# Three weight-slot queues, a new order of stages, and LayerNorm on VectorE alone in a hybrid encoder layer

### What is the reference?

```python
h = x @ w_in[l]     # 1024 -> 8192 columns
u, v, q, f_pre, i_in, og, g_a, g_b = jnp.split(h, splits, axis=-1)
y_a = sgu_mixer(gelu(u), gelu(v), ...)      # u * (W_s LN(v) + b) in blocks of 128 positions
y_b = hgrn2_mixer(q, f_pre, i_in, og, ...)  # recurrence over chunks of 64, 8 heads, 128x128 state
merged = sigmoid(g_a) * (y_a @ w_branch[l, 0]) + sigmoid(g_b) * (y_b @ w_branch[l, 1])
x = layer_norm(ALPHA * x + merged @ w_out[l], ln1_g[l], ln1_b[l])
ffn = conv_ffn(x, ffn_w_up[l], ffn_conv_w[l], ffn_conv_b[l], ffn_w_down[l])  # width 2816
ple = sigmoid(x @ ple_w_gate[l]) * (p[l] @ ple_w_proj[l])
x = layer_norm(ALPHA * x + ffn + ple, ln2_g[l], ln2_b[l])
```

### What was edited?

The slot pools become three: two slots for HGRN, three for merge, three for the channel mixer and PLE. Each pair of heads of `h_stage` gets its own start key, relative to the tile's period: -85, -25, 15 and 80, so that the first two pairs of the next tile have keys inside the merge stage of this one. The scheduler takes as ready whatever could start within 0.2 us (0.6 us on ScalarE) of the earliest, and its model of DMA bandwidth is raised. In `b_stage`, all four blocks of the PLE gate are computed ahead of the four of the down projection. In LayerNorm the mean is subtracted from the eight chunks on VectorE, straight out of PSUM, and each is then multiplied by the reciprocal deviation; GpSimd has no part in it. The affine of the residual after the first LayerNorm follows in a loop of its own, with later keys. Some temporaries of HGRN use other buffers, and the bf16 rotation shrinks from four to two.

```diff
--- before.py
+++ after.py
@@ -20,12 +20,14 @@
 SLOT = 2048
-NSLOT_A = 3
-NSLOT_B = 4
+NSLOT_H = 2
+NSLOT_R = 3
+NSLOT_B = 3
 PERIOD = 310.0
-SPAN_H = 205.0
-SPAN_B = 195.0
-LAG_B = 10.0
+H_KEY = (-85.0, -25.0, 15.0, 80.0)
+H_SPAN = 40.0
+B_KEY, B_SPAN = 0.0, 170.0
+R_KEY, R_SPAN = 172.0, 135.0
 GBATCH = 4
@@ -280,7 +282,7 @@
                 for st, op in ready:
-                    if st <= lo + 1e-9:
+                    if st <= (lo + 0.6 if e == "act" else lo + 0.2):
                         k = op.key
@@ -303,7 +305,7 @@
                 b = max(dma_free, st + 1.0)
-                dma_free = b + op.nbytes / 230000.0
+                dma_free = b + op.nbytes / 320000.0
                 end = dma_free + 1.2
@@ -414,8 +416,8 @@
         TB_ = Rot([(t32b[:, i, :], Buf(f"t32b_{i}")) for i in range(6)])
-        tbf = sb("tbf", [128, 4, TT], BF16)
-        SBFR = Rot([(tbf[:, i, :], Buf(f"tbf{i}")) for i in range(4)])
+        tbf = sb("tbf", [128, 2, TT], BF16)
+        SBFR = Rot([(tbf[:, i, :], Buf(f"tbf{i}")) for i in range(2)])
         acc = sb("acc", [128, 2, TT], F32)
@@ -454,9 +456,10 @@
         epst = sb("epst", [128, 3], F32)
-        wsl = [sb(f"wsl{i}", [128, SLOT], BF16) for i in range(NSLOT_A + NSLOT_B)]
-        WA = Pool("wsa", wsl[:NSLOT_A], False)
-        WB = Pool("wsb", wsl[NSLOT_A:], False)
+        wsl = [sb(f"wsl{i}", [128, SLOT], BF16) for i in range(NSLOT_H + NSLOT_R + NSLOT_B)]
+        WH = Pool("wsh", wsl[:NSLOT_H], False)
+        WR = Pool("wsr", wsl[NSLOT_H:NSLOT_H + NSLOT_R], False)
+        WB = Pool("wsb", wsl[NSLOT_H + NSLOT_R:], False)
         nsl = {id(w): i for i, w in enumerate(wsl)}
@@ -578,12 +581,13 @@
 
-        def h_stage(t):
+        def h_stage(t, b0):
             xbf, XB = xbfs[t % 2], XBs[t % 2]
             for p in range(4):
-                wf = wload(WA, f"win3_{p}", w_in[12 + p], SLOT, t)
+                setk(b0 + H_KEY[p], H_SPAN / 19.0)
+                wf = wload(WH, f"win3_{p}", w_in[12 + p], SLOT, t)
                 pf = [proj(wf, s, xbf, XB) for s in range(2)]
-                wi = wload(WA, f"win4_{p}", w_in[16 + p], SLOT, t)
+                wi = wload(WH, f"win4_{p}", w_in[16 + p], SLOT, t)
                 for s in range(2):
@@ -612,15 +616,15 @@
                         out=itm[:, ip, 2 * tp:2 * tp + 2, :], in_=v.ap[:].rearrange("p (a c) -> p a c", c=256), func=AF.Copy))
-                wq = wload(WA, f"win2_{p}", w_in[8 + p], SLOT, t)
+                wq = wload(WH, f"win2_{p}", w_in[8 + p], SLOT, t)
                 for s in range(2):
...
                     v = proj(wq, s, xbf, XB)
-                    th, TH = TA_.next()
+                    th, TH = FT[s][3]
                     fw.act([v], [TH], lambda e, v=v, th=th: e.activation(out=th, in_=v.ap[:], func=AF.Tanh, scale=0.5), tset="G")
...
                         out=q2, in0=th, scalar=1.0, in1=v.ap[:], op0=ALU.add, op1=ALU.mult), n=560)
-                wg = wload(WA, f"win5_{p}", w_in[20 + p], SLOT, t)
+                wg = wload(WH, f"win5_{p}", w_in[20 + p], SLOT, t)
                 for s in range(2):
...
@@ -720,12 +724,12 @@
             fw.act([LRS], [LRS], lambda e: e.activation(out=rs, in_=rs, func=AF.Exp, scale=-0.5), tset="L")
-            fw.dve([mb, LRS], [LNM], lambda e, mb=mb: e.scalar_tensor_tensor(
-                out=nm, in0=mb.ap[:], scalar=-1.0, in1=rs, op0=ALU.mult, op1=ALU.mult), n=560)
+            for dj in range(KC):
+                fw.dve([R[dj], mb], [R[dj]], lambda e, dj=dj, mb=mb: e.tensor_tensor(
+                    out=resid[:, dj, :], in0=resid[:, dj, :], in1=mb.ap[:], op=ALU.subtract))
 
...
             fw.dve([R[dj], LRS], [R[dj]], lambda e: e.tensor_tensor(out=resid[:, dj, :], in0=resid[:, dj, :], in1=lnt[:, 0, :], op=ALU.mult))
-            fw.pool([R[dj], LNM], [R[dj]], lambda e: e.tensor_tensor(out=resid[:, dj, :], in0=resid[:, dj, :], in1=lnt[:, 1, :], op=ALU.add), 1.65)
 
...
@@ -827,6 +831,8 @@
                     bias=cs("ln1b", dj, 1), scale=cs("ln1g", dj, 1)), ptrs=2)
+            fw.key += 14.0
+            for dj in range(KC):
                 fw.dve([R[dj], LB], [R[dj]], lambda e, dj=dj: e.tensor_scalar(
@@ -868,7 +874,6 @@
                 sp_ = wload(WB, f"wpg{dp}", w_pg[dp], SLOT, t)
-                t1s = []
                 for j in range(2):
@@ -882,6 +887,7 @@
                         out=resid[:, dj, :], in0=th, scalar=0.5, in1=resid[:, dj, :], op0=ALU.mult, op1=ALU.add), n=560)
+            for dp in range(4):
                 parts = []
@@ -910,27 +916,23 @@
 
-        PE_H, PE_R, PE_B = 76.0, 110.0, 134.0
-
-        def at(key, rate):
+        def setk(key, rate):
             fw.key = key
...
 
-        at(0.0, SPAN_H / PE_H)
-        h_stage(0)
-        at(SPAN_H, (PERIOD - SPAN_H) / PE_R)
+        h_stage(0, 0.0)
+        setk(R_KEY, R_SPAN / 110.0)
         r_stage(0)
...
             if t + 1 < NT:
-                at(b0 - 60.0, 0.0)
+                setk(b0 - 110.0, 0.0)
                 load_x(t + 1)
-                at(b0, SPAN_H / PE_H)
-                h_stage(t + 1)
-            at(b0 + LAG_B, SPAN_B / PE_B)
+                h_stage(t + 1, b0)
+            setk(b0 + B_KEY, B_SPAN / 134.0)
             b_stage(t)
             if t + 1 < NT:
-                at(b0 + SPAN_H, (PERIOD - SPAN_H) / PE_R)
+                setk(b0 + R_KEY, R_SPAN / 110.0)
                 r_stage(t + 1)
```

More of the change, by code:

```diff
@@ L696, in h_stage @@
                     fw.pe(ITM[ip] + [AT_, SBH, Q2], [vo], fo, 86, 12)
-                    sq, SQ = SBFR.next()
+                    sq, SQ = at, AT_
                     fw.act([vo], [SQ], lambda e, vo=vo, sq=sq: e.activation(out=sq, in_=vo.ap[:], func=AF.Square))
@@ L744, in r_stage @@
             for cbk in range(4):
-                wv = wload(WA, f"win1_{cbk}", w_in[4 + cbk], SLOT, t)
+                wv = wload(WR, f"win1_{cbk}", w_in[4 + cbk], SLOT, t)
                 for tp in range(2):
@@ L761, in r_stage @@
             for cbk in range(4):
-                wu = wload(WA, f"win0_{cbk}", w_in[cbk], SLOT, t)
+                wu = wload(WR, f"win0_{cbk}", w_in[cbk], SLOT, t)
                 for j in range(2):
@@ L792, in r_stage @@
                 for (gi, wname, wsrc, rhs, RB) in ((6, "wa", w_a, ya, YA), (7, "wb", w_b, yb, YB)):
-                    wg = wload(WA, f"win{gi}_{dp}", w_in[gi * 4 + dp], SLOT, t)
+                    wg = wload(WR, f"win{gi}_{dp}", w_in[gi * 4 + dp], SLOT, t)
                     ths = []
@@ L799, in r_stage @@
                         ths.append((th, TH))
-                    wm = wload(WA, f"{wname}{dp}", wsrc[dp], SLOT, t)
+                    wm = wload(WR, f"{wname}{dp}", wsrc[dp], SLOT, t)
                     for j in range(2):
@@ L816, in r_stage @@
             for dp in range(4):
-                wo = wload(WA, f"wo{dp}", w_o[dp], SLOT, t)
+                wo = wload(WR, f"wo{dp}", w_o[dp], SLOT, t)
                 for j in range(2):
```

### What does the profiler show before the change?

How to read it: one execution, slowest core, us unless ns; L and a number is a source line. 1 busy time by engine, 2 the same in 40 slices (tenths; PEclk the granted TensorE clock), 3 DMA queues, 4 the chain that set the end, 5 groups by cost and what they waited for, 6 DMA issues and landing times.

```text
span 2897.0 us, 44025 instructions; the slowest of 8 cores (2887.6 to 2897.0 us)
## 1 busy us (share of the span) xinstructions
PE 2480.1 (86%) x13411; PEld 1263.4 (44%) x13666; DVE 1794.3 (62%) x2931; ACT 1617.4 (56%) x2401; POOL 366.9 (13%) x598
## 2 busy tenths in 40 slices
PE   2776898887998979989899879989799888998695
PEld 1442444433454434544455334544345444454242
DVE  3552785346766487655865567664876558655654
ACT  2640696225865178543876358651785438663442
POOL 1001211111102021010100111020210101001201
PEclk8799899999999999999999999999999999999898
DMA  9789497953346424464345534464244643445242
GB/s 188 174 176 195 127 200 185 224 173 110 131 141 192 144 96 147 135 189 138 109 138 158 175 109 131 141 194 141 96 147 134 190 138 109 138 144 177 67 150 93
DMA packets 119750, 430.53 MB, mean 149 GB/s; under 512 B 13280, under 2 KB 13408, under 8 KB 119520
## 3 DMA queue, kind: packets, MB, share of 16 engines
q1 hardware_dynamic: 103968, 373.95, 38.9%
q0 software_dynamic: 15552, 53.75, 12.3%
HBM read 422.13 MB, written 59.24 MB: 166 GB/s over the span
## 4 chain that ended last, share of the span: by engine, by line
PE 65%; DVE 9%; issue 9%; ACT 8%; DMA 8%; POOL 1%; DVEq 0%; ACTq 0%; POOLq 0%; SPq 0%; another core or an unknown queue 0%
PE pg L572 56%; DVE sb_resid L727 3%; PE pg L609 3%; DMA sb_wsl<-w_in 3%; PE pg L754 2%; DMA scr_win<-sb_wsl 1%; DMA sb_wsl<-w_pg 1%; DMA scr_wpg<-sb_wsl 1%; DVE sb_vn L776 1%; DVE sb_resid L830 1%; PE pd L662 1%; PE pg L878 1%; DVE sb_ft L596 1%; ACT sb_xbf L827 1%; PE pg L781 1%
## 5 line engine op out<-in xcount | busy, mean ns | idle before, releaser
L572 PE MATMUL pg<-sb_xbf,sb_wsl 128*128 128x512 bf16 x6244 | 1464.2, 388 | 150.7 <-DVE sb_resid L830 49.5
L572 PEld LDWEIGHTS pg<-sb_xbf,sb_wsl 128*128 128x128 bf16 x6400 | 626.6, 100 | 895.4 <-issue 214.4
L728 POOL TENSOR_TENSOR sb_resid<-sb_resid,sb_lnt 128x512 f32<-128x512 f32 x128 | 204.9, 1631 | 989.6 <-DVE sb_resid L727 989.6
L572 PE MATMUL pg<-sb_arena,sb_wsl 128*128 128x512 bf16 x1377 | 317.7, 379 | 1.8
L804 DVE SCALAR_TENSOR_TENSOR sb_t32a<-sb_t32a,pg 128x512 f32<-128x512 f32 x96 | 66.0, 688 | 307.2 <-PE pg L572 307.2
L798 ACT ACTIVATE sb_t32a<-pg 128x512 f32<-128x512 f32 x96 | 57.3, 597 | 332.6 <-PE pg L572 331.0
L572 PEld LDWEIGHTS pg<-sb_arena,sb_wsl 128*128 128x128 bf16 x1408 | 135.3, 98 | 153.7 <-issue 1.3
L856 DVE SCALAR_TENSOR_TENSOR sb_t32b<-sb_gs,sb_cst,sb_t32b 128x512 f32<-128x512 f32 x176 | 130.9, 748 | 83.2 <-ACT sb_t32b L854 81.8
L727 DVE TENSOR_TENSOR sb_resid<-sb_resid,sb_lnt 128x512 f32<-128x512 f32 x128 | 179.7, 1468 | 0.0
L867 DVE TENSOR_TENSOR sb_arena<-pg,sb_t32b 128x512 bf16<-128x512 f32 x176 | 121.1, 689 | 75.4 <-PE pg L572 72.3
L609 PE MATMUL pg<-sb_wsl,sb_xbf 128*128 128x256 bf16 x1024 | 136.1, 293 | 27.7 <-ACT sb_ft L590 23.1
(11 more groups left out here) (151 smaller groups left out, 3270.9 us busy)
## 6 DMA issues: line engine op xcount, KB each, us to landing
sb_wsl<-scr_win SPq DMA_DIRECT2D x224, 512.0 KB, 3.5
sb_wsl<-scr_wug SPq DMA_DIRECT2D x77, 512.0 KB, 4.2
sb_wsl<-scr_wuv SPq DMA_DIRECT2D x77, 512.0 KB, 3.8
sb_wsl<-scr_wdn SPq DMA_DIRECT2D x56, 512.0 KB, 3.6
sb_resid<-xT SPq DMA_DIRECT2D x32, 512.0 KB, 5.6
sb_wsl<-w_in POOLq DMA_DIRECT2D x32, 512.0 KB, 8.1
scr_win<-sb_wsl SPq DMA_DIRECT2D x32, 512.0 KB, 6.8
outT<-sb_resid SPq DMA_DIRECT2D x32, 512.0 KB, 4.1
```

Source lines behind the costliest of these rows:

```text
L572: last = e.matmul(out, lhsT=slot[:, k * 256 + j * 128:k * 256 + (j + 1) * 128], rhs=rhs3[:, k0 + k, :], start=(k0 + k == 0), stop=(k0 + k ...
L728: fw.pool([R[dj], LNM], [R[dj]], lambda e: e.tensor_tensor(out=resid[:, dj, :], in0=resid[:, dj, :], in1=lnt[:, 1, :], op=ALU.add), 1.65)
```

### What were the times without the change?

| | before |
|---|---|
| median of 3 runs | 2899.77 us (2898.42 to 2901.63) |
| profiled execution | 2898.58 us, span 2897.0 us (slowest core) |
| TensorE busy | 2480.1 us (86%) |
| VectorE busy | 1794.3 us (62%) |
| ScalarE busy | 1617.4 us (56%) |
| GpSimd busy | 366.9 us (13%) |
| granted TensorE clock, mean | 0.942 to 0.947 |
| chain that ended last | PE 65%, DVE 9%, issue 9%, ACT 8%, DMA 8% |

### What did the forecast say?

TensorE was taken to bound the middle of the kernel. 70 us from its waits and 5 us from the last tile's LayerNorm, 0 for the PLE gate: 2900 - 75 = 2825 us, range 2755 to 2900.

### Did it help?

Change in run time: -4.2%.

The change made the kernel faster: 2779 us (2775.5 to 2780.8; executions in which one die ran at a lower clock are left out here and below, so that some times rest on two), a ratio of 0.958 to the kernel before, interval 0.956 to 0.960. That is 4.2%, some 120 us, where 75 us were forecast.

A forecast was written before the change was run, and what follows sets the result against it.

The forecast's parts named there:

- HGRN's slots and keys: Merge stage: the next tile's first two head pairs, with own slots and keys, fill about half of TensorE's named waits: 70 us.
- 5 to LayerNorm: Last tile, where nothing covers LayerNorm: subtract and multiply, 11.0 us, replace multiply and GpSimd add, 13.5 us; 5 us added.
- the waits already counted: TensorE's named idle waits, 135.4 us in all; LayerNorm's shortening was said to lie mostly in them.
- those three waits: TensorE's waits: normalised gate value 66.1 us, first LayerNorm's affine 49.5 us, its bf16 output 19.8 us.
- 135 us of named waits: TensorE's idle time for gate value, first LayerNorm's affine and bf16 output, 135.4 us; about half to be filled.
- the gate value's wait: TensorE's wait for the normalised gate value: 66.1 us in 8 times.
- the wait for the affine: TensorE's wait behind the first LayerNorm's affine: 49.5 us in 7 times.
- I count nothing for the start: Early, 60 to 215 us, DMA share reaches 0.81; weight traffic there is unchanged, so no gain counted.
- The PLE gate's place: Moving the PLE gate changes order only: 0.
- The loss that the other side rested on: FFN's three slots for four: 0.4 us idle at each of 304 loads loses 122 us, 2947 us; chance of slower 0.14.

### Why the time came inside the range, but not by the sum

The main cause of the outcome is LayerNorm's new arithmetic, together with a schedule that can use it. Put into the old kernel alone it gave some 50 us (2849 us); taken alone out of the changed one it cost some 85 us (2863 us), of a gain of 120. All the rest of the change, without it, gained some 36 us, so about 35 us come only from the two together.

That the time fell inside the range is in part luck. Of the 75 us forecast, 70 were put down to HGRN's slots and keys and 5 to LayerNorm: the first was too much (all of the change but LayerNorm brought 36), the second far too little, and the two errors went opposite ways.

**LayerNorm was counted at 5 us for the last tile and nothing elsewhere: this term failed.** The durations that the prediction read were right: it put multiply and add at 13.5 us and subtract and multiply at 11.0, and behind the last LayerNorm, where nothing covers it, they took 13.7 and 10.3. There the chain from the variance to the last output fell from 18.8 to 12.1 us, and the end of the program moved 11.9 us closer to that LayerNorm. What failed is the step that all else "lies mostly in the waits already counted", whose closing it put down to HGRN's slots. In the old kernel the new LayerNorm alone took those three waits from 135.4 to 76.6 us and gained some 50, so there they were LayerNorm's to close. In the changed kernel they were at 29.6 us with the old LayerNorm, and the new one gained some 85 more, 8.6 us in each tile's period; all of TensorE's waits went from 331.3 to 265.4 us.

Two things make up the gain. First, before the change the GpSimd add not only followed the multiply, it also slowed it: 1468 ns for 686, over 128 of them 100 us, on the chain of waits (3% of 2897 us is 87 us, and the page showed it). With both operations on VectorE but the mean still last, the ratio was 0.974, for 0.988 with the add on GpSimd. Second, the subtracts can start before the deviation is known: moving the mean ahead, which also saves the shifted mean, brought the ratio from 0.974 to 0.958. The split is rough, as the times of the version with the mean last on VectorE scatter from 2807.7 to 2833.8 us; by the period the first step is worth 6.2 us and the second 2.5.

**HGRN's own slots and keys were to fill half of 135 us of named waits, 70 us: the waits closed, but the time did not follow.** In the whole change the three fell from 135.4 to 20.3 us. But with all of the change except the new LayerNorm they were already down to 29.6 us, and the kernel gained only some 36 us, as all of TensorE's waits fell by no more than 45.7 (377.0 to 331.3). With HGRN's temporaries back in the shared rotations the gate value's wait was 1.0 us and the kernel took as long as before the change, with waits for DMA at 130.1 us for 51.9. And the slots and temporaries alone, in the old kernel, made it 0.7% slower. On top of the new LayerNorm they are worth some 12 us (ratio 0.983 to 0.979).

**The keys, which the prediction named beside the slots, are worth about half a per cent, if anything:** with the old keys and the rest of the change the kernel took 2782 us, although the wait for the affine then was 64.4 us for 14.1. The scheduler takes what is ready, so what may be ready counts for more: with one slot queue for HGRN and merge it took 2912 and 2918 us, with the shared temporaries it was at a ratio of 1.000. Each of these two, with everything else in place, undoes the whole gain. Neither is a clean price of sharing: one queue was tried with the new keys only, and the shared bf16 rotation had two buffers where the kernel before had four. The prediction did not speak of the temporaries.

**"I count nothing for the start" came out as a sum, not in its reason.** The weight traffic there was the same as the prediction had it (a DMA share of 0.87 up to the first LayerNorm, before and after). Against the kernel before, that LayerNorm comes 9.7 us later and the third tile's 24.7 us earlier, where two periods of 10.3 us less would give 20.6. But the start does move with the parts: slots and temporaries alone brought the first LayerNorm 21.9 us later (338.9 for 317.0). A version without the new modelled DMA bandwidth, the place of the PLE gate, the late affine and the new keys was, in the profiled executions, 46 us behind one that lacked only the new keys, and all of it arose before the third tile's first LayerNorm (1036.4 against 988.7 us). Which of the first three does it is not settled; 26 us come before the stretch that the PLE gate or the affine could touch, which speaks for the bandwidth figure. The PLE gate's place, counted at 0, was not tried by itself.

**The wider test for ready operations was not in the sum.** It took 76 loads of ScalarE's tables out, 97 us of that engine, and 5.8 us out of the period; but the third tile came 16.0 us later, and some 15 us of the time are left.

**The loss that the other side rested on did not come:** with three slots for the channel mixer TensorE works 297 of 310 us in the steady state (1670 to 1980 us), for 277 before. Its waits for weights of that stage are 13.6 us in the first tile (w_up, w_dn and w_pg: 5.7 + 4.8 + 3.1) and 0.5 us in all later ones. The fourth slot was not put back alone.

So the parts don't add up: LayerNorm alone gains some 50 us, slots and temporaries alone lose 18, both together gain 61, the wider test brings some 15 more, and the rest of the change some 40, most of it at the start.

### What carries over to other kernels?

When a pass runs as a pair on two engines, compare each operation's mean with a like operation elsewhere on the page: 1468 ns beside 683 ns was the price of the neighbour, and the chain of waits had it at 3%. A wait that is listed by name is not a sum to be earned: ask what TensorE would wait for next, and look at the sum of all its waits and at the period of a tile, by one marker per tile, instead. In this list-scheduled program the slots and buffers decided more than the priorities did; how much of that is sharing and how much their number stays open.

### What did the hardware show beside the forecast?

VectorE is slowed while GpSimd works on the residual, and not only in the multiply. All instances of the multiply (L727, now L732), the affine (L830, now L836) and HGRN's scan (L596, now L600), min/median/max in ns, before:

```profile
L727 DVE TENSOR_TENSOR sb_resid<-sb_resid,sb_lnt x128: 679/1748/1766, 321.7 to 2883.8; 128x512 f32<-128x512 f32 x128
```

```profile
L830 DVE TENSOR_SCALAR sb_resid<-sb_resid,sb_lbc x64: 515/536/1486, 329.6 to 2733.1; 128x512 f32<-128x512 f32 x64
```

```profile
L596 DVE TENSOR_TENSOR_SCAN sb_ft<-sb_msk,sb_ft x64: 1201/1218/2279, 37.3 to 2545.1; 128x512 f32<-128x512 bf16 x64
```

and after:

```profile
L732 DVE TENSOR_TENSOR sb_resid<-sb_resid,sb_lnt x128: 680/686/693, 331.2 to 2774.4; 128x512 f32<-128x512 f32 x128
```

```profile
L836 DVE TENSOR_SCALAR sb_resid<-sb_resid,sb_lbc x64: 532/543/549, 338.4 to 2625.2; 128x512 f32<-128x512 f32 x64
```

```profile
L600 DVE TENSOR_TENSOR_SCAN sb_ft<-sb_msk,sb_ft x64: 1197/1224/1227, 35.8 to 2406.4; 128x512 f32<-128x512 bf16 x64
```

Each of the seven long scans before (2.27 to 2.28 us) overlaps a LayerNorm add on GpSimd by 1.2 us, and no other scan overlaps one; the changed kernel with the add back on GpSimd has no scan beside an add, and its longest is 1226 ns. Once GpSimd has no part in LayerNorm, the longest multiply goes from 1766 to 693 ns, the longest affine from 1486 to 549 ns and the longest scan from 2279 to 1227 ns; the shortest of each are within 20 ns of the old ones. The Trainium skill (GPSIMD Engine Reference, Specifications) says that GpSimd shares its SBUF interfaces with VectorE and contends with VectorE instructions that have two SBUF inputs or run in a 2-port mode; the trace agrees as to the multiply, with its two SBUF inputs (median 1748 ns against 686). The subtract, which reads PSUM and one SBUF input, was not run beside a GpSimd add.
